# A scan's state array laid out chunk-major instead of state-pair-major

**Profiler page.** How to read it: one execution, slowest core, us unless ns; L and a number is a source line. 1 busy time by engine, 2 the same in 40 slices (tenths; PEclk the granted TensorE clock), 3 DMA queues, 4 the chain that set the end, 5 groups by cost and what they waited for, 6 DMA issues and landing times.

```text
span 1499.6 us, 17437 instructions
## 1 busy us (share of the span) xinstructions
PE 1311.2 (87%) x6970; PEld 1159.8 (77%) x6970; DVE 620.1 (41%) x808; ACT 359.8 (24%) x617; POOL 420.2 (28%) x278
## 2 busy tenths in 40 slices
PE   1335688977798969989999999999999999999995
PEld 0225687965474558889999999999999999999894
DVE  3369654999970744331212121212121212121267
ACT  2334233201102724442121212121212121212116
POOL 1244301293002432134131313131313131313115
PEclk7558799987688979999999999999999999999998
DMA  5652112155956123412111111111111111111043
GB/s 163 206 190 74 65 42 81 29 196 185 198 155 199 57 84 124 136 57 85 43 43 42 42 42 42 42 41 43 40 44 39 44 39 45 40 44 40 3 141 127
DMA packets 99466, 125.63 MB, mean 84 GB/s; under 512 B 7762, under 2 KB 79740, under 8 KB 96252
## 3 DMA queue, kind: packets, MB, share of 16 engines
q1 hardware_dynamic: 98780, 122.65, 26.5%
q0 software_dynamic: 640, 2.36, 0.4%
HBM read 105.59 MB, written 19.40 MB: 83 GB/s over the span
## 4 chain that ended last, share of the span: by engine, by line
PE 77%; DVE 5%; DMA 4%; ACT 3%; SPq 2%; issue 1%; POOL 1%; DVEq 0%; ACTq 0%; POOLq 0%
PE banks L719 22%; PE banks L720 22%; PE banks L721 22%; PE banks L924 2%; PE banks L948 2%; PE banks L927 1%; PE banks L921 1%; SPq L426 1%; PE banks L834 1%; DVE acc L1772 1%; DMA posr<-in_pos_rows 1%; PE banks L863 1%; DMA u<-z_dram 1%; ACT sq L1295 1%; DMA wc<-wc_dram 1%
## 5 line engine op out<-in xcount | busy, mean ns | idle before, releaser
L719 PE MATMUL banks<-nt_hi,f13h 128*128 128x384 f32 x1056 | 360.1, 341 | 3.8 <-POOL f13l L677 3.8
L720 PE MATMUL banks<-nt_lo,f13h 128*128 128x384 f32 x1056 | 357.0, 338 | 0.0
L721 PE MATMUL banks<-nt_hi,f13l 128*128 128x384 f32 x1056 | 356.9, 338 | 0.0
L1717 DVE TENSOR_TENSOR fv<-sa,banks 128x384 f32<-128x384 f32 x66 | 36.6, 554 | 486.3 <-PE banks L721 477.0
L719 PEld LDWEIGHTS banks<-nt_hi,f13h 128*128 128x128 f32 x1056 | 199.0, 188 | 5.4 <-issue 5.0
L720 PEld LDWEIGHTS banks<-nt_lo,f13h 128*128 128x128 f32 x1056 | 199.1, 189 | 0.4
L721 PEld LDWEIGHTS banks<-nt_hi,f13l 128*128 128x128 f32 x1056 | 199.3, 189 | 0.0
L683 POOL TENSOR_TENSOR f_lo<-fv,f_hi 128x384 fp32r<-128x384 f32 x66 | 68.2, 1033 | 400.7 <-ACT f_hi L1334 400.7
L719 PE MATMUL banks<-f2h,f_hi 128*128 128x512 f32 x396 | 154.8, 391 | 2.5 <-DVE te L1767 2.5
L1736 DVE TENSOR_TENSOR acc<-acc,banks 128x512 f32<-128x512 f32 x162 | 111.4, 688 | 109.8 <-PE banks L721 109.8
L720 PE MATMUL banks<-f2l,f_hi 128*128 128x512 f32 x396 | 154.2, 389 | 0.0
(11 more groups left out here) (266 smaller groups left out, 1822.5 us busy)
## 6 DMA issues: line engine op xcount, KB each, us to landing
fst<-in_ffn_w SPq DMA_DIRECT2D x66, 512.0 KB, 3.8
ad<-in_ada_w SPq DMA_DIRECT2D x24, 1024.0 KB, 8.6
wst<-in_w_in SPq DMA_DIRECT2D x10, 512.0 KB, 4.2
u<-z_dram SPq DMA_DIRECT2D x64, 72.0 KB, 2.8
wc<-wc_dram SPq DMA_DIRECT2D x2, 2304.0 KB, 12.9
x_dram<-xr SPq DMA_DIRECT2D x9, 512.0 KB, 3.0
xe<-x_dram SPq DMA_DIRECT2D x9, 512.0 KB, 4.5
out<-acc SPq DMA_DIRECT2D x9, 512.0 KB, 2.6
```

The costliest lines, as they stand in the source:

```text
L719: nc.tensor.matmul(out, hi_w, hi_x, start=start, stop=False)
L720: nc.tensor.matmul(out, hi_w, lo_x, start=False, stop=False)
L721: return nc.tensor.matmul(out, lo_w, hi_x, start=False, stop=stop)
L1717: TT(fv[b % 2][:, :], sa[b % 2][:, :], B[2 + b % 2][:, 0:BW], ALU.mult).then_inc(sem("f_made"), 1)
```

**Old kernel.**

- median of three runs: 1496.32 us (1490.86 to 1497.82)
- the profiled execution: its time, its span: 1501.47 us, 1499.6 us
- busy: TensorE, VectorE, ScalarE, GpSimd: 1311.2, 620.1, 359.8, 420.2 us
- eviction of chunk inputs into `st` (L1174, ScalarE): 32 of 412 ns, from 215.9 to 244.1 us
- block steps (L1585 to L1590, VectorE): 64 of about 1195 ns, from 246.4 us
- carry steps (L1602 to L1609, VectorE): 56 of 677 to 700 ns, from 321.2 us
- copy of the final states, the scan's end (L1615): starts at 358.0 us
- Output matmuls on `st` (L924, L927, TensorE): 256 records, from 395.5 to about 464 us

**Computes.**

```python
lam_bar = jnp.exp(lam * dt)
bu = jnp.einsum('blgh,gph->blgp', ug, b_bar)
h = _diag_scan(bu, lam_bar, h0, rev)          # h[t] = lam_bar * h[t-1] + bu[t], forward and backward
y = y + jnp.einsum('blgp,ghp->blgh', h, cmat).real.reshape(Bn, L, D_SSM)
finals.append(h[:, 0] if rev else h[:, -1])
```

**Change tried.** The slot becomes the outermost of the three axes inside each real or imaginary half, and the state pair the innermost. All accesses to `st`, and the temporaries of the scan, change their strides; the instructions and their number stay as they are.

```diff
+SLOT = Q * NBL
-    turned = at("turned", [P, 2, Q, NBL], O_UZ + 9280)
+    turned = at("turned", [P, 2, NBL, Q], O_UZ + 9280)
...
                     for r in range(2):
-                        base = (r * Q + gp) * SLOTS
-                        mm(out, wc[p0:p0 + 64, r, gp, HD:HD + P], view(st, base, [[BS, NBL], [1, BL]], p0, 64), start=False, stop=False)
+                        base = r * Q * SLOTS + gp
+                        mm(out, wc[p0:p0 + 64, r, gp, HD:HD + P], view(st, base, [[Q, NBL], [SLOT, BL]], p0, 64), start=False, stop=False)
                     for r in range(2):
-                        base = (r * Q + NPAIR + gp) * SLOTS
-                        last = mm(out, wc[p0:p0 + 64, r, NPAIR + gp, 0:P], view(st, base + SLOTS - 2, [[-BS, NBL], [-1, BL]], p0, 64), start=False, stop=(r == 1))
+                        base = r * Q * SLOTS + (BL - 1) * SLOT + (NBL - 1) * Q + NPAIR + gp
+                        last = mm(out, wc[p0:p0 + 64, r, NPAIR + gp, 0:P], view(st, base, [[-Q, NBL], [-SLOT, BL]], p0, 64), start=False, stop=(r == 1))
...
-                    A_(view(st, q * SLOTS + 1, [[Q * SLOTS, 2], [BS, NBL], [1, BL]]),
+                    A_(view(st, SLOT + q, [[Q * SLOTS, 2], [Q, NBL], [SLOT, BL]]),
                        view(B[VB[c % 3]], 0, [[UC, 2], [BL, NBL], [1, BL]]), ACT.Copy).then_inc(sem("v_evac"), 1)
...
         def state(k, flip=False):
-            return view(st, k + (Q * SLOTS if flip else 0), [[-Q * SLOTS if flip else Q * SLOTS, 2], [SLOTS, Q], [BS, NBL]])
+            return view(st, k * SLOT + (Q * SLOTS if flip else 0), [[-Q * SLOTS if flip else Q * SLOTS, 2], [Q, NBL], [1, Q]])

-        ar = view(banks, 0, [[0, 2], [1, Q], [0, NBL]])
-        ai = view(banks, 1024 + 480, [[512, 2], [1, Q], [0, NBL]])
-        held = view(banks, 1024, [[512, 2], [NBL, Q], [1, NBL]])
+        ar = view(banks, 0, [[0, 2], [0, NBL], [1, Q]])
+        ai = view(banks, 1024 + 480, [[512, 2], [0, NBL], [1, Q]])
+        held = view(banks, 1024, [[512, 2], [Q, NBL], [1, Q]])
...
-        DL = NPAIR * SLOTS + BS
-        lift = [view(banks, 512 * r, [[NPAIR, 2], [1, NPAIR], [Q, BL]]) for r in range(2)]
-        carried = [view(banks, 1024 + 512 * e, [[NPAIR * BL, 2], [BL, NPAIR], [1, BL]]) for e in range(2)]
+        DL = NPAIR + Q
+        lift = [view(banks, 512 * r, [[NPAIR, 2], [Q, BL], [1, NPAIR]]) for r in range(2)]
+        carried = [view(banks, 1024 + 512 * e, [[NPAIR * BL, 2], [NPAIR, BL], [1, NPAIR]]) for e in range(2)]
         for m in range(1, NLB):
-            end = [view(st, r * Q * SLOTS + BS * m - 1, [[DL, 2], [SLOTS, NPAIR], [0, BL]]) for r in range(2)]
-            own = [view(st, r * Q * SLOTS + BS * m + 1, [[DL, 2], [SLOTS, NPAIR], [1, BL]]) for r in range(2)]
+            end = [view(st, r * Q * SLOTS + BL * SLOT + (m - 1) * Q, [[DL, 2], [0, BL], [1, NPAIR]]) for r in range(2)]
+            own = [view(st, r * Q * SLOTS + SLOT + m * Q, [[DL, 2], [SLOT, BL], [1, NPAIR]]) for r in range(2)]
...
```

More of the change, by code:

```diff
@@ L1568, in _ @@
         nc.vector.tensor_copy(view(banks, 1536 + 480, [[1, Q]]), powi[:, CH, :]).then_inc(sem("h0"), 1)
-        step(nc.vector.memset(view(st, 0, [[SLOTS, 2 * Q], [BS, NBL]]), 0.0))
+        step(nc.vector.memset(view(st, 0, [[Q * SLOTS, 2], [1, SLOT]]), 0.0))
         for r, x in enumerate((X_HRE, X_HIM)):
-            nc.vector.tensor_copy(view(st, r * Q * SLOTS, [[SLOTS, NPAIR]]), pv[:, x:x + NPAIR]).then_inc(sem("h0"), 1)
-            nc.vector.tensor_copy(view(st, (r * Q + NPAIR) * SLOTS + BS, [[SLOTS, NPAIR]]), pv[:, x + NPAIR:x + Q]).then_inc(sem("h0"), 1)
+            nc.vector.tensor_copy(view(st, r * Q * SLOTS, [[1, NPAIR]]), pv[:, x:x + NPAIR]).then_inc(sem("h0"), 1)
+            nc.vector.tensor_copy(view(st, r * Q * SLOTS + Q + NPAIR, [[1, NPAIR]]), pv[:, x + NPAIR:x + Q]).then_inc(sem("h0"), 1)
         dve.wait_ge(sem("h0"), 6)
         def state(k, flip=False):
-            return view(st, k + (Q * SLOTS if flip else 0), [[-Q * SLOTS if flip else Q * SLOTS, 2], [SLOTS, Q], [BS, NBL]])
-        ar = view(banks, 0, [[0, 2], [1, Q], [0, NBL]])
-        ai = view(banks, 1024 + 480, [[512, 2], [1, Q], [0, NBL]])
-        held = view(banks, 1024, [[512, 2], [NBL, Q], [1, NBL]])
+            return view(st, k * SLOT + (Q * SLOTS if flip else 0), [[-Q * SLOTS if flip else Q * SLOTS, 2], [Q, NBL], [1, Q]])
+        ar = view(banks, 0, [[0, 2], [0, NBL], [1, Q]])
+        ai = view(banks, 1024 + 480, [[512, 2], [0, NBL], [1, Q]])
+        held = view(banks, 1024, [[512, 2], [Q, NBL], [1, Q]])
         turn = turned[:, :, :, :]
@@ L1611, in _ @@
         for r in range(2):
-            nc.vector.tensor_copy(view(st, r * Q * SLOTS + BS, [[DL, 2], [SLOTS, NPAIR], [BS, NLB - 1]]),
-                                  view(st, r * Q * SLOTS + BS - 1, [[DL, 2], [SLOTS, NPAIR], [BS, NLB - 1]])).then_inc(sem("entries"), 1)
+            nc.vector.tensor_copy(view(st, r * Q * SLOTS + Q, [[DL, 2], [Q, NLB - 1], [1, NPAIR]]),
+                                  view(st, r * Q * SLOTS + BL * SLOT, [[DL, 2], [Q, NLB - 1], [1, NPAIR]])).then_inc(sem("entries"), 1)
         dve.wait_ge(sem("entries"), 2)
         nc.vector.tensor_copy(view(fins, 0, [[Q, 2], [NPAIR, 2], [1, NPAIR]]),
-                              view(st, SLOTS - 1, [[Q * SLOTS, 2], [NPAIR * SLOTS - (NBL - 1) * BS, 2], [SLOTS, NPAIR]])).then_inc(sem("scan_done"), 1)
+                              view(st, BL * SLOT + (NBL - 1) * Q, [[Q * SLOTS, 2], [NPAIR - (NBL - 1) * Q, 2], [1, NPAIR]])).then_inc(sem("scan_done"), 1)
         dve.wait_ge(sem("gated"), 4)
```

**Estimate beforehand.** The prediction took TensorE and the transfers feeding it to set the end, and summed 1496.3 + 2 (evictions) + 16 (strided matmul reads) = 1514 us, 8 times in 10 between 1494 and 1538; slower 57%.

**Effect.** New time over old: 1.0238, so slower.

The changed kernel takes 1529.89 us against 1495.67 us for the kernel before (medians of nine and ten runs): slower, ratio 1.0238 with a 95% interval of 1.0218 to 1.0259. The profiled execution took 1526.58 us, span 1524.8 us. Every line number behind the first hunk is one higher than before.

The account below looks back on a forecast made before the run.

Parts of the forecast that it names:

- The scan's gain: VectorE's state scan: 64 contiguous block steps at some 755 ns instead of 1193 give back about 28 us, 0 counted.
- The evictions: ScalarE writes states with a long stride: 0.27 us more per 288 elements, mostly hidden, some 2 us left.
- The term that fell short: Output matmuls' strided moving reads: 256 state records each grow by roughly 60 to 80 ns, 15 to 20 us.
- The rival in which TensorE hides the strided read: Output matmuls: TensorE's slow full-precision stream hides the stride, nothing is added, some 1498 us; no chance of its own given.
- The way to the other side: Output matmuls' moving read free, earlier scan and convolution relieve TensorE's neighbours between 366 and 395 us: near 1487 us.

**Why the prediction was right in direction and short in size.**

**The main cause.** The output matmuls read their states with a long stride, and that costs twice. The output stage works in groups of ten records, two of a Toeplitz matmul and eight on states. At the full clock a group takes 2.57 us instead of 1.62 us, 119 ns more for each state record (0.955 us over 8). And under such groups TensorE's granted clock fell from a share of 1.00 to 0.50, that is from 2.4 to 1.2 GHz, in the third group in the trace, and a group then took 3.02 us. The stage from the first output matmul to the next load went from 75.64 to 108.50 us. With the new strides put alone into the old kernel it took 1528.84 us; with the old contiguous reads put alone into the new kernel, 1495.57 us, as before (ratio 0.9984, 0.9964 to 1.0003).

**The sum of it.** Eight groups run at half clock in both kernels; then come modulation matmuls, and behind them 24 groups. Before, they took 39.4 us (23 of 1.615 us and one of 2.24 us, as the clock rose). After, they took 3 x 2.57 + 21 x 3.02 = 71.1 us: 31.7 us more. The later modulation matmuls took 1.86 us twice instead of 1.00 us at the lower clock, 1.7 us more, and the first ones 0.7 us less. That makes 32.7 of the 32.9 us. Had the clock stayed up, an estimated 24 x 0.955 = 22.9 us would have been lost.

**Clock against stride.** At half clock, in the first eight groups, a contiguous group took 3.00 us and a strided one 3.02 us. In the state in which the changed kernel mostly ran, the stride itself therefore cost next to nothing: nearly all of what a group lost (3.02 - 1.615 = 1.40 us) is what half the clock costs a contiguous group (3.00 - 1.615 = 1.39 us). Even the Toeplitz matmuls, which read no state, went from 19.4 to 26.1 us. Halving the number of strided reads hence recovered little: with only the forward reads strided the kernel took 1524.73 us. What it is in the strided reads that brings the clock down was not isolated; the traces, one of each kernel, show that it stayed up in the two kernels with contiguous reads and fell in all five with reads at a step of 4 elements or more among them, with TensorE busy throughout. The Trainium skill, "TensorE: Matmul & The Clock Gate", Part 1, says that the array is throttled by default and that activity releases it. The rise at the dense modulation matmuls agrees with that. The 24 us before it, in which the changed kernel's TensorE was busy for 23.63 us at half clock, and the fall, which came without an idle stretch in these rows, do not follow from it.

**The scan's gain lies off the path: right.** The prediction put a contiguous block step at 755 ns and 28 us of gain, and counted none of it. It measured 756 ns, and the final states were copied from 325.3 us on instead of 358.0 us. The convolution then waited 16.11 us for GpSimd, and VectorE idled 86.99 us instead of 48.32 us for the gate.

**The evictions: right size, no cost.** ScalarE's strided evictions were to take 0.27 us more each, with some 2 us left on the path. They took 680 instead of 412 ns, 0.27 us more, and the kernel that keeps them and reads in runs is not slower; the 2 us cannot be seen in these runs.

**The term that fell short.** The prediction said that a state record would grow "by roughly 60 to 80 ns: 15 to 20 us", supposing that a column pays what an element pays in ScalarE's strided eviction, "part of it hidden at the lower clock". The price was near: 119 ns for 144 columns is 0.83 ns a column, where ScalarE's eviction pays (849 - 492) / 384 = 0.93 ns an element. That the lower clock hides it was right too (3.02 against 3.00 us a group). What was wrong is the share of the stage at each level. In the trace before, 8 of 32 groups ran at half clock; the prediction hid about half of the price, and it took the clock as given. With the clock of before the term would have been the estimated 22.9 us. But the strided reads also brought the clock down, and the stage lost 32.9 us. The forecast of 1514 us was 16 us short. That its range of 1494 to 1538 us held the measured time is in part luck, since neither a term nor a rival of it was a fall of the clock. The rival in which TensorE hides the strided read, ending at some 1498 us, describes the half clock alone; at the full clock four forward records took 1.22 us against 0.76 us.

**The way to the other side did not come.** A free moving read, with relief from the earlier scan, was to end near 1487 us. With the read made contiguous and the scan left early the kernel took 1495.57 us (ratio 0.9984, 0.9964 to 1.0003): the earlier scan gave nothing that these runs can show.

**What to carry to other kernels.**

A layout is chosen for the engine on the path: here it made 28 us of work faster where nobody waited for it, and made TensorE's moving reads strided where everybody did. Before turning an array around, list each reader and writer, and look at which of them the chain of waits passes through. A stage in which the granted clock changes its level cannot be priced record by record: look at the granted clock by stretches, and ask whether the change can make it fall.

**What was not expected of the hardware.**

- The price of a strided moving read is a step. Four forward records took 0.76 us contiguous and 0.78 us at a step of 2 elements; four backward records took 0.65 us contiguous, 1.21 us at a step of 4 and 1.15 us at the change's step of 288. The Trainium skill, "Advanced Engine Details and Errata", section "SBUF Cachelines", gives lines of 16 bytes and says that two hits on a line are needed to absorb the access latency. With 4-byte elements that makes two hits at a step of 2 and one at a step of 4, and this trace agrees.
- The clock fell, and stayed at 0.50 for 69 us, although TensorE was busy for 69.00 of 69.00 us. With one strided matmul in four, equal runs of one program were spread from 1503.42 to 1524.42 us.
- VectorE's copy of 64 elements of final states went from 224 ns to 3099 ns. It ran from 325.32 to 328.42 us, beside one GpSimd instruction from 325.06 to 328.36 us; before, no GpSimd instruction ran beside it (357.98 to 358.20 us). It cost nothing here, and why it waited was not tried.
